# A convolution stage whose order over tiles and chunks is changed, and a third tile normalized from x

## The chip, the cores and the metric

One Trainium2 chip, a program on 8 NeuronCores, each with its own prompt and 16 of the 128 sample sequences; the cores exchange nothing. The metric is the device time of the slowest core in microseconds, as the median of several runs.

## The reference

A decoder trunk of two layers on rows of 1024 channels. Each layer, cut to what matters here:

```python
h = rmsnorm(x, norm1_g); z = h @ w_in                 # za zg zp gate_a gate_b, 1024 each
a = za * sigmoid(zg)
a, new_conv = causal_dwconv(a, prev_conv, conv_dw)    # 31 taps per channel
a = silu(layernorm(a + conv_b)) @ w_conv_out
p, new_pool = multiscale_pool(zp, prev_pool, pos0)    # trailing means of 2, 4, 8, 16, minus zp
p = einsum(p by groups, w_pool) * pool_scale
x = x + (sigmoid(gate_a) * a + sigmoid(gate_b) * p) @ w_out
up = causal_dwconv(rmsnorm(x, norm2_g) @ w_up, prev_ffn, ffn_dw)    # 3 taps
x = x + (gelu(g) * v) @ w_down
```

A final RMSNorm follows. Prompts start with 16 meta tokens and zero state; the samples are 8 new rows each behind given states (30 rows of a, 15 of zp, 2 of up), and the new states are outputs too.

## The kernel before

Channels lie on the partitions, in 8 chunks of 128; tokens lie along the free dimension. A core has 2064 prompt and 128 sample tokens, done in two groups that pass through both layers one after the other. Group 0 has two tiles of 510 tokens; group 1 has two of 510 and a third of 152 (24 prompt tokens and the samples). g, l, c and t.idx number group, layer, chunk and tile; p is a chunk of the pooling branch, which runs from 7 down to 0.

The kernel is written by hand as one program for each engine; what runs on an engine runs in the written order, and engines meet at semaphores (`wait_ge(S[name], key)`). TensorE takes its PSUM banks from a ring of six with `take()`, which waits until the last user of the bank has read it (`freed`); banks 6 and 7 serve sums of norms, layer norm sums and, at the start of a stage, the second tile's chunk 0.

A convolution stage (one for each group and layer, so four) starts on TensorE with, for each tile in turn, za and zg of chunks 0 and 1 (L436 to L452, called four: row chunk kc of h in the outer loop, each behind the norm of that row chunk) and then the pooling products zp of chunks 7 and 6 (L454 to L458). After that comes a loop over c = 2..7: za and zg of chunk c for all tiles, the depthwise convolution `conv(c - 2)`, zp of chunk 7 - c.

The depthwise convolution runs on TensorE too (L477), as matmuls of 32 by 32 diagonal blocks on `shift`, a copy of a's chunk that holds its 128 channels at four shifts. `shifted()` (L648) makes it with 16 DMAs, each of 32 partitions: for chunk 0 eight from SP and eight from ScalarE's queue, for the others all from SP. They need `glu` of that chunk for all tiles: ScalarE's sigmoid of zg (`gate`, L690) and VectorE's multiply with za (`gated`, L985), which also keeps output tails (`tailA`). In group 1 they need `fsa` too: `past_samples()` (L937) puts the samples' states from `sconv` into the chunk, after both `sconv` and `spool` have landed. These are loaded by GpSimd (L1325 to L1327, with `sffn`) once the last down projection is through. VectorE's `past_a(c)` (L950) for c = 2 reuses chunk 0's buffer, so it waits for chunk 0's copies; `gated(2, t)` follows it and, for each tile, `window(7, t)`, the trailing sum of the pooling branch.

ScalarE's `pooled()` (L705) copies zp from PSUM to `zext`. At the start of a stage ScalarE does for each tile: the gates of chunks 0 and 1, the two pooled copies; then its eight DMAs of `shift`. During group 1's first stage it also issues the stores of group 0's y from x (L774, four per tile, `store_chunk`) and, later, the loads of x for group 1 (L794).

While group 0's last down projection runs (`down_units`, 16 units of one output chunk and tile, 22 matmuls each), group 1's first norm is made ahead. x still holds group 0, so its tokens come into `xahead`, a buffer for one tile at a time: SP loads a tile when the norm of the one before is done (L1398 to L1402). At unit `ahead_unit(t)` ScalarE squares the 8 chunks, TensorE sums them over channels (`norm_sum`, L408) and ScalarE makes the root; a unit later VectorE writes h. The third tile's columns of x are used by no tile of group 0 and are loaded during layer 1 (L1395).

GpSimd issues all weight loads in a fixed plan into six slots, each when the sixth block before is used up, and multiplies `act` in the up projection.

Of the kernel before, what the change touches and what calls it, by code (L numbers as in the profile page):

```python
# [305 lines left out]
    return b[:, 0:t.n] if len(t.segs) == 1 else wins(b[:, 0:t.n], 8, 0, 8)  # L306


def mix_units(G):

    return [(2 * q + cc, t) for q in (3, 2, 1, 0) for t in G.tiles for cc in range(2)]
# [52 lines left out]

def ahead_unit(t):

    return (4, 9, 12)[t.idx]


def store_chunk(k):  # L370

    return 2 + k


def load_unit(t, k):
# [8 lines left out]
def pe_program(K):  # L384
    nc, pe, S, bk = K.nc, K.pe, K.s, K.bk
    freed = {}
# [38 lines left out]
    for G in GROUPS:  # L425
        g, t0 = G.idx, G.tiles[0]
        for l in range(DEPTH):


            if (g, l) == (0, 0):  # L430
                for c in range(NCH):
                    norm_sum("n1", G, l, c, t0)
            wa, wg, wz = weight("za", g, l, 0), weight("zg", g, l, 0), None
            for t in G.tiles:

                four = [(take((nm, g, l, c, t.idx), 6 + (nm == "zg") if (t.idx, c) == (1, 0) else None), nm, w, c)  # L436
                        for c in (0, 1) for nm, w in (("za", wa), ("zg", wg))]
                for kc in range(8):
                    pe.wait_ge(S["hn"], ("n1", g, l, t.idx, kc))
                    for b, nm, w, c in four:  # L440
                        ins = nc.tensor.matmul(K.bank[b][:, 0:t.n], lhsT=w[:, kc, 128 * c:128 * (c + 1)], rhs=K.h[:, kc, t.lo:t.lo + t.n],  # L441
                                               start=(kc == 0), stop=(kc == 7))
                        if kc == 7:
                            ins.then_inc(S[nm].hit((g, l, c, t.idx)), 1)

                    for _ in range(2):
                        if kc > 2 and pend:
                            norm_sum(*pend.pop(0))
                while pend:
                    norm_sum(*pend.pop(0))  # L450
                for b, nm, w, c in four:
                    freed[b] = (S["glu" if nm == "za" else "sga"], (g, l, c, t.idx))  # L452
                wz = wz or weight("zp", g, l, 3)
                for p in (7, 6):  # L454
                    i = (g, l, p, t.idx)
                    b = take(("zp",) + i)
                    dense(b, wz, p % 2, K.h, t, "zp", i)
                    freed[b] = (S["zx"], i)  # L458
                if (g, l, t.idx) == (0, 0, 0):
                    for c in range(NCH):  # L460
                        norm_sum("n1", G, l, c, G.tiles[1])

            def conv(c):

# [192 lines left out]
def act_program(K):  # L657
# [44 lines left out]
    for G in GROUPS:  # L702
        g, t0 = G.idx, G.tiles[0]
        for l in range(DEPTH):
# [35 lines left out]
            for t in G.tiles:  # L740
                if (g, l) == (0, 0):
                    for c in range(3 * t.idx, NCH):
                        act.wait_ge(K.xpart[t.idx][c // 2], 0)
                        square_x("n1", G, l, c, t)
                    root("n1", G, l, t)
                for c in (0, 1):
                    gate("zg", "a", "sga", "glu", (g, l, c, t.idx), t.n)
                if (g, l, t.idx) == (0, 0, 0):

                    for c in range(3):  # L750
                        act.wait_ge(K.xpart[1][c // 2], 0)
                        square_x("n1", G, l, c, G.tiles[1])
                if l > 0 and t.idx == 0:
                    for t2 in G.tiles[2:]:
                        root("n1", G, l, t2)
                for p in (7, 6):
                    pooled(p, t)

            act.wait_ge(S["fha"], (g, l, 0))
            if G.has_s:  # L760
                act.wait_ge(S["fsa"], (g, l, 0))
            act.wait_ge(S["glu"], (g, l, 0, G.end))
            shifted(nc.scalar, S["rina"], (g, l), K, G, 0, (2, 3))
            act.wait_ge(S["pin"], "vecs")
            for c in range(2, NCH):
                for t in G.tiles:
# [115 lines left out]
            for u, (d, t) in enumerate(down_units(G, l)):  # L882
                for t2 in GROUPS[g + 1].tiles if l + 1 == DEPTH and not G.last else []:
                    if u == ahead_unit(t2):

                        act.wait_ge(S["xain"], t2.idx)
                        for c in range(NCH):
                            square(("n1", g + 1, 0, t2.idx, c), K.xa[:, c, 0:t2.n], t2.n, "sq")
                        root("n1", GROUPS[g + 1], 0, t2)
                if t.idx < 2:  # L890
                    act.wait_ge(S["xd"], (g, l, d, t.idx))
                    square_x(kind, G, nl, d, t)
                    if d == NCH - 1:
                        root(kind, G, nl, t)
# [9 lines left out]
def dve_program(K):  # L904
# [70 lines left out]
    for G in GROUPS:  # L975
        g = G.idx
        for l in range(DEPTH):
# [95 lines left out]
            for t in G.tiles:  # L1073

                late = G.tiles[t.idx + 1] if l > 0 and t.idx < G.end else None
                if (g, l) == (0, 0):
                    norm("n1", G, l, t)
                if late:
                    norm_part("n1", G, l, late, range(4 if t.idx == 0 else NCH))
                for c in (0, 1):  # L1080
                    gated(c, t)
                if late and t.idx == 0:
                    norm_part("n1", G, l, late, range(4, NCH))
                if (g, l, t.idx) == (0, 0, 0):
                    for c in (0, 1):
                        past_a(G, l, c)
                        matrices(G, l, c)
            if G.has_s:
                for c in (0, 1):
                    past_samples(G, l, K.aext[c], 30, K.sconv[:, c, :], "fsa", (g, l, c))  # L1090
                    past_samples(G, l, K.zext[1 - c], 15, K.spool[:, 7 - c, :], "fsz", (g, l, 7 - c))
            for c in (0, 1):
                keep_a(c)

            for c in range(2, NCH + 2):
                p = 9 - c
                if c < NCH:
                    past_a(G, l, c)
                    if G.has_s:
                        past_samples(G, l, K.aext[c % 2], 30, K.sconv[:, c, :], "fsa", (g, l, c))  # L1100
                for t in G.tiles:
                    if c < NCH:
                        gated(c, t)
                    window(p, t)
                if c < NCH:
                    keep_a(c)
                keep_z(p)
# [124 lines left out]
            for u, (d, t) in enumerate(down_units(G, l)):  # L1232
# [4 lines left out]
                if ahead:  # L1237
                    for t2 in GROUPS[g + 1].tiles:
                        if u == ahead_unit(t2) + 1:
                            dve.wait_ge(S["xain"], t2.idx)  # L1240
                            norm("n1", GROUPS[g + 1], 0, t2, ahead=True)
                if (kind == "n1" or not G.last) and t.idx == 1 and d >= 6:
                    norm_part(kind, G, nl, G.tiles[0], (0, 1) if d == 6 else range(2, NCH))
                elif kind == "fin" and G.last and t.idx == 1 and d in (4, 5):
# [13 lines left out]
def pool_program(K):  # L1258
# [53 lines left out]
    for i, (tag, _, _) in enumerate(K.plan):  # L1312
# [7 lines left out]
        if (kind, q) == ("za", 1) and GROUPS[g].has_s:  # L1320
# [3 lines left out]
                pool.wait_ge(S["dn"], (pg, pl_, NCH - 1, GROUPS[pg].end))  # L1324
            P_.dma_start(out=K.sconv[:].rearrange("p c n -> p (c n)"), in_=K.ap["state_conv"][l]).then_inc(S["stin"].hit(("c", l)), 16)  # L1325
            P_.dma_start(out=K.spool[:].rearrange("p c n -> p (c n)"), in_=K.ap["state_pool"][l]).then_inc(S["stin"].hit(("p", l)), 16)
            P_.dma_start(out=K.sffn[:].rearrange("p c n -> p (c n)"), in_=K.ap["state_ffn"][l]).then_inc(S["sfin"].hit(l), 16)  # L1327
        load_weight(i)
    while done[0] < len(units):
# [4 lines left out]
def sp_program(K):  # L1334
# [27 lines left out]
    for G in GROUPS:  # L1362
        g = G.idx
        for l in range(DEPTH):
# [25 lines left out]
            elif l + 1 == DEPTH:  # L1390
# [4 lines left out]
                        nc.sync.dma_start(out=K.x[:, :, t.lo:t.lo + t.n], in_=a["tokens"][:, xcols(N, t)].rearrange("p (c n) -> p c n", n=t.n)  # L1395
                                          ).then_inc(K.xin[t.idx].hit(N.idx), 16)
                sp.wait_ge(S["am"], (g, l, NF - 1, G.end))
                for t in N.tiles:  # L1398
                    if t.idx > 0:
                        sp.wait_ge(S["hn"], ("n1", N.idx, 0, t.idx - 1, NCH - 1))  # L1400
                    nc.sync.dma_start(out=K.xa[:, :, 0:t.n], in_=a["tokens"][:, xcols(N, t)].rearrange("p (c n) -> p c n", n=t.n)
# [96 lines left out]
```

## Time and profile before

| | |
|---|---|
| median of 3 runs | 2270.41 us (2269.27 to 2272.85) |
| profiled execution, its own time | 2270.02 us |
| its span, slowest core | 2269.0 us |
| span of the eight cores | 2256.7 to 2269.0 us |
| mean granted TensorE clock | 0.973 to 0.977 |
| TensorE matmul busy | 2099.1 us, 93% |
| VectorE, ScalarE, GpSimd busy | 1267.3, 898.3, 392.1 us |
| DMA | 212.06 MB, 93 GB/s |

The profile is of one execution. Its stages lie at about 21 to 300 us, 530 to 800, 1056 to 1377 and 1651 to 1974 (convolution and merge, for group 0 layers 0 and 1, then group 1), each followed by the up and down projections. A granted clock of 1.00 is 2.4 GHz and 0.50 is 1.2 GHz. PE is the matmul side of TensorE.

### The profile page before, as it was taken

What the parts mean: (1) busy time and instruction counts of PE and PEld (TensorE: products, weight loads), DVE (VectorE), ACT (ScalarE), POOL (GpSimd) and SP (SyncE); (2) the same over time, 40 slices, a digit from 0 to 9 for tenths busy, and PEclk for the clock granted to TensorE, in tenths of its full rate; (3) what the DMA queues carried; (4) which work ended last, traced back from release to release, by engine and by line L of the source; (5) the groups of instructions that cost most, each with busy time, mean ns of one, the idle gap of its engine ahead of it and who ended that gap; (6) DMA issues with size and microseconds to landing.
All of it is one profiled execution on the core that took longest, in us unless ns stands there. A gap on an engine that the chain in (4) does not pass through costs nothing.

```text
span 2269.0 us, 39827 instructions; the slowest of 8 cores (2256.7 to 2269.0 us)
## 1 busy us (share of the span) xinstructions
PE 2099.1 (93%) x13440; PEld 1018.8 (45%) x13440; DVE 1267.3 (56%) x2360; ACT 898.3 (40%) x1775; POOL 392.1 (17%) x529
## 2 busy tenths in 40 slices
PE   5898999998998999997798899999979979999996
PEld 2343444443443444433454445555535534455553
DVE  3545477723646487623564548885137455588823
ACT  3235255512234255432235525553123363365511
POOL 1000024410000034400000002443000000044410
PEclk9999999999998999999899999999999999999998
DMA  7743444435652544445885243333376533333334
GB/s 145 177 100 62 75 75 75 73 67 113 153 107 41 84 80 80 80 116 99 190 190 131 66 74 60 72 57 72 73 142 146 132 57 67 57 57 59 71 74 93
DMA packets 82358, 212.06 MB, mean 93 GB/s; under 512 B 16272, under 2 KB 32400, under 8 KB 81808
## 3 DMA queue, kind: packets, MB, share of 16 engines
q0 software_dynamic: 38880, 133.71, 33.7%
q1 hardware_dynamic: 37392, 64.65, 11.1%
q10 hardware_dynamic: 5888, 11.16, 1.6%
q8 instruction: 113, 1.85, 0.3%
q14 instruction: 85, 0.70, 0.1%
HBM read 285.42 MB, written 16.78 MB: 133 GB/s over the span
## 4 chain that ended last, share of the span: by engine, by line
PE 81%; DVE 6%; issue 4%; ACT 4%; DMA 3%; ACTq 1%; DVEq 0%; SPq 0%; POOL 0%; POOLq 0%
PE bank L577 29%; PE bank L419 27%; PE bank L624 14%; PE bank L477 6%; PE bank L441 3%; DMA shift<-aext 2%; PE bank L408 2%; ACT sg L697 1%; ACTq L653 1%; DVE wsum L1148 1%; PE bank L491 1%; DVE sg L1171 1%; DMA xahead<-tokens 1%; DVE f L1148 1%; ACT sq L666 1%
## 5 line engine op out<-in xcount | busy, mean ns | idle before, releaser
L577 PE MATMUL bank<-h,wslot 128*128 128x512 bf16 x2816 | 616.1, 379 | 4.2 <-DVE x L1190 2.7
L419 PE MATMUL bank<-h,wslot 128*128 128x510 bf16 (+1 forms) x2880 | 576.2, 352 | 10.6 <-ACT sg L697 8.0
L577 PEld LDWEIGHTS bank<-h,wslot 128*128 128x128 bf16 x2816 | 271.3, 98 | 327.3 <-issue 6.1
L419 PEld LDWEIGHTS bank<-h,wslot 128*128 128x128 bf16 x2880 | 262.0, 98 | 298.2 <-issue 37.9
L1214 DVE SCALAR_TENSOR_TENSOR accg<-bank,fw,accg 128x510 f32<-128x510 f32 (+1 forms) x440 | 293.7, 668 | 102.4 <-ACT accg L872 101.9
L624 PE MATMUL bank<-act,wslot 128*128 128x510 bf16 (+1 forms) x1760 | 338.0, 349 | 0.0
L1295 POOL TENSOR_TENSOR act<-acc,gl 128x510 bf16<-128x510 f32 (+1 forms) x220 | 246.2, 1119 | 397.6 <-ACT gl L854 351.1
L1214 DVE SCALAR_TENSOR_TENSOR acc<-bank,fw,acc 128x510 f32<-128x510 f32 (+1 forms) x440 | 292.6, 665 | 11.5 <-ACT acc L872 11.0
L697 ACT ACTIVATE sg<-bank 128x510 f32<-128x510 f32 (+1 forms) x240 | 125.4, 531 | 296.3 <-PE bank L419 188.3
L666 ACT ACTIVATE sq<-x 128x510 bf16<-128x510 f32 (+1 forms) x176 | 97.7, 571 | 361.6 <-DVE x L1236 261.1
L624 PEld LDWEIGHTS bank<-act,wslot 128*128 128x128 bf16 x1760 | 160.9, 98 | 160.6 <-issue 1.6
L1236 DVE TENSOR_TENSOR x<-bank,x 128x510 f32<-128x510 f32 (+1 forms) x80 | 49.0, 614 | 271.4 <-PE bank L624 271.4
L872 ACT ACTIVATE accg<-bank,fw 128x510 f32<-128x510 f32 (+1 forms) x220 | 139.7, 635 | 141.7 <-PE bank L577 141.7
L1281 POOL DMA_DIRECT2D wslot<-w_in x80 | 42.5, 537 | 838.5 <-PE bank L419 654.3
L477 PE MATMUL bank<-shift,dcv 128*32 128x510 bf16 (+2 forms) x3072 | 136.6, 332 | 40.1 <-DVE aext L993 24.3
L419 PE MATMUL bank<-pm,wslot 128*128 128x510 bf16 (+1 forms) x800 | 172.7, 349 | 0.0
L872 ACT ACTIVATE acc<-bank,fw 128x510 f32<-128x510 f32 (+1 forms) x220 | 137.7, 626 | 72.8 <-PE bank L577 71.7
L419 PE MATMUL bank<-cs,wslot 128*128 128x510 bf16 (+1 forms) x640 | 135.8, 356 | 11.2 <-ACT cs L817 9.9
L854 ACT ACTIVATE gl<-accg 128x510 f32<-128x510 f32 (+1 forms) x220 | 123.9, 563 | 52.7 <-DVE accg L1214 52.6
L477 PEld LDWEIGHTS bank<-shift,dcv 128*32 128x32 bf16 x3072 | 68.8, 99 | 109.7 <-issue 62.2
L1162 DVE SCALAR_TENSOR_TENSOR pm<-sg,bank 128x510 bf16<-128x510 f32 (+1 forms) x80 | 46.5, 608 | 117.0 <-PE bank L419 94.2
L408 PE MATMUL bank<-sq,onesD 128*128 128x510 bf16 (+1 forms) x200 | 68.9, 359 | 44.3 <-ACT sq L666 42.0
(93 smaller groups left out, 1607.2 us busy)
## 6 DMA issues: line engine op xcount, KB each, us to landing
wslot<-w_up POOLq DMA_DIRECT2D x88, 512.0 KB, 6.6
wslot<-w_in POOLq DMA_DIRECT2D x80, 512.0 KB, 7.2
shift<-aext SPq DMA_DIRECT2D x240, 105.1 KB, 3.1
wslot<-w_down POOLq DMA_DIRECT2D x32, 512.0 KB, 6.9
shift<-aext SPq DMA_DIRECT2D x240, 65.6 KB, 2.8
wslot<-w_conv_out POOLq DMA_DIRECT2D x16, 512.0 KB, 8.3
wslot<-w_out POOLq DMA_DIRECT2D x16, 512.0 KB, 7.4
wslot<-w_down POOLq DMA_DIRECT2D x16, 384.0 KB, 9.4
```

Source lines behind the costliest of these rows:

```text
L408: nc.tensor.matmul(K.bank[b][:, 0:t.n], lhsT=K.onesD[:, :], rhs=K.sq[sq_slot(K, i)][:, 0:t.n], start=(c == 0), stop=(c == NCH - 1)).then_i ...
L419: ins = nc.tensor.matmul(K.bank[b][:, 0:t.n], lhsT=w[:, kc, 128 * cc:128 * (cc + 1)], rhs=src[:, kc, t.lo:t.lo + t.n], start=(kc == 0), st ...
L441: ins = nc.tensor.matmul(K.bank[b][:, 0:t.n], lhsT=w[:, kc, 128 * c:128 * (c + 1)], rhs=K.h[:, kc, t.lo:t.lo + t.n], start=(kc == 0), stop ...
L477: ins = nc.tensor.matmul(cols(K.bank[b][32 * q:32 * q + 32, :], seg), lhsT=w[:, 4 * j + q, :], rhs=ext(r[:, q, :], G, 30, seg, 4 * j), sta ...
L577: return nc.tensor.matmul(K.bank[b][:, 0:2 + t.n if one else 10 * NWIN], lhsT=w[:, kc, 128 * cc:128 * (cc + 1)], rhs=rhs, start=(kc == 0), ...
L624: ins = nc.tensor.matmul(K.bank[b][:, 0:t.n], lhsT=w[:, kc % 8, 128 * (d % 2):128 * (d % 2 + 1)], rhs=K.act[:, kc, t.lo:t.lo + t.n], start ...
L666: nc.scalar.activation(out=K.sq[i % 3][:, 0:n], in_=src, func=AF.Square).then_inc(S[sig].hit(key[1:] if sig == "lsq" else key), 1)
L697: nc.scalar.activation(out=K.sg[k % 3][:, 0:n], in_=K.bank[bk.get((src,) + i, 0)][:, 0:n], func=AF.Tanh if half else AF.Sigmoid, scale=0.5 ...
L854: nc.scalar.activation(out=K.gl[k % 3][:, 0:t.n], in_=K.accg[bk.get(("accg",) + i, 0)][:, 0:t.n], func=AF.Gelu_apprx_tanh).then_inc(S["gl" ...
L872: nc.scalar.activation(out=tile_cols(dst, t), in_=up_cols(b, t, 0), func=AF.Identity, scale=K.fw[l][:, fc, 2:3]).then_inc(S[sig].hit(i), 1)
L1214: nc.vector.scalar_tensor_tensor(out=a, in0=up_cols(K.bank[bk.get((side,) + key, 0)], t, back), scalar=K.fw[l][:, fc, 2 - back:3 - back], ...
L1295: P_.tensor_tensor(out=K.act[:, f, t.lo:t.lo + t.n], in0=K.acc[K.bk.get(("acc",) + i, 0)][:, 0:t.n], in1=K.gl[K.bk.get(("gl",) + i, 0)][:, ...
```

## The change

At the start of a stage a tile now does chunk 0 alone; chunk 1 of all these tiles follows, and then their pooling products 7 and 6. The exception is the first tile where its norm alone is ready at the start (group 0, and layer 1 of group 1), which keeps the old order. ScalarE issues its part of chunk 0's copies before the gates of chunk 1. VectorE puts the samples' state into chunk 0 before it multiplies chunk 1, and makes the first trailing sum, `window(7, tile 0)`, before `past_a(2)`. The third tile of group 1 is squared and normalized from x, at units 6 and 7 and not 12 and 13, and has no load into `xahead`. The y stores of group 0 leave one chunk later, and `sffn` is loaded later, ahead of the weight block gb 3.

```diff
+def first_chunks(G, l, t):
+    return (0, 1) if t.idx == 0 and (G.first or l > 0) else (0,)
+def second_tiles(G, l):
+    return [t for t in G.tiles if len(first_chunks(G, l, t)) == 1]
 def ahead_unit(t):
-    return (4, 9, 12)[t.idx]
+    return (4, 9, 6)[t.idx]
 def store_chunk(k):
-    return 2 + k
+    return 3 + k
# TensorE
+            def pooled_first(t):
+                for p in (7, 6):
+                    i = (g, l, p, t.idx)
+                    wz = weight("zp", g, l, 3)
+                    b = take(("zp",) + i)
+                    dense(b, wz, p % 2, K.h, t, "zp", i)
+                    freed[b] = (S["zx"], i)
...
-                        for c in (0, 1) for nm, w in (("za", wa), ("zg", wg))]
+                        for c in first_chunks(G, l, t) for nm, w in (("za", wa), ("zg", wg))]
...
-                wz = wz or weight("zp", g, l, 3)
-                for p in (7, 6):
-                    i = (g, l, p, t.idx)
-                    b = take(("zp",) + i)
-                    dense(b, wz, p % 2, K.h, t, "zp", i)
-                    freed[b] = (S["zx"], i)
+                if len(four) == 4:
+                    pooled_first(t)
...
+            for t in second_tiles(G, l):
+                for nm, w, done in (("za", wa, "glu"), ("zg", wg, "sga")):
+                    i = (g, l, 1, t.idx)
+                    b = take((nm,) + i)
+                    dense(b, w, 1, K.h, t, nm, i)
+                    freed[b] = (S[done], i)
+            for t in second_tiles(G, l):
+                pooled_first(t)
# ScalarE
-                for c in (0, 1):
+                for c in first_chunks(G, l, t):
                     gate("zg", "a", "sga", "glu", (g, l, c, t.idx), t.n)
...
-                for p in (7, 6):
-                    pooled(p, t)
+                if t not in second_tiles(G, l):
+                    for p in (7, 6):
+                        pooled(p, t)
...
             shifted(nc.scalar, S["rina"], (g, l), K, G, 0, (2, 3))
+            for t in second_tiles(G, l):
+                gate("zg", "a", "sga", "glu", (g, l, 1, t.idx), t.n)
+            for t in second_tiles(G, l):
+                for p in (7, 6):
+                    pooled(p, t)
...
-                        act.wait_ge(S["xain"], t2.idx)
+                        if t2.idx > G.end:
+                            act.wait_ge(K.xin[t2.idx], g + 1)
+                        else:
+                            act.wait_ge(S["xain"], t2.idx)
                         for c in range(NCH):
-                            square(("n1", g + 1, 0, t2.idx, c), K.xa[:, c, 0:t2.n], t2.n, "sq")
+                            src = K.x[:, c, t2.lo:t2.lo + t2.n] if t2.idx > G.end else K.xa[:, c, 0:t2.n]
+                            square(("n1", g + 1, 0, t2.idx, c), src, t2.n, "sq")
# VectorE
-                for c in (0, 1):
+                for c in first_chunks(G, l, t):
                     gated(c, t)
...
             if G.has_s:
+                past_samples(G, l, K.aext[0], 30, K.sconv[:, 0, :], "fsa", (g, l, 0))
+            for t in second_tiles(G, l):
+                gated(1, t)
+            if G.has_s:
+                past_samples(G, l, K.aext[1], 30, K.sconv[:, 1, :], "fsa", (g, l, 1))
                 for c in (0, 1):
-                    past_samples(G, l, K.aext[c], 30, K.sconv[:, c, :], "fsa", (g, l, c))
                     past_samples(G, l, K.zext[1 - c], 15, K.spool[:, 7 - c, :], "fsz", (g, l, 7 - c))
...
+                if c == 2:
+                    window(p, G.tiles[0])
                 if c < NCH:
                     past_a(G, l, c)
...
-                    window(p, t)
+                    if (c, t.idx) != (2, 0):
+                        window(p, t)
...
-                            norm("n1", GROUPS[g + 1], 0, t2, ahead=True)
+                            norm("n1", GROUPS[g + 1], 0, t2, ahead=t2.idx <= G.end)
# GpSimd: the sffn load
+        if (kind, q) == ("gb", 3) and GROUPS[g].has_s:
             P_.dma_start(out=K.sffn[:].rearrange("p c n -> p (c n)"), in_=K.ap["state_ffn"][l]).then_inc(S["sfin"].hit(l), 16)
# SP: the loads of xahead
-                for t in N.tiles:
+                for t in N.tiles[:G.nt]:
```

## Rows read from the trace of the kernel before

**Rows 1.** Waits of PE: line, waited for, us in total, times, longest us.
```profile
PE bank L408 <- ACT sq L666: 42.0, 20, 9.8
...
PE bank L477 <- DVE aext L993: 24.3, 2, 12.6
PE bank L477 <- DMA shift<-aext: 15.1, 2, 7.6
```
**Rows 2.** Timeline, first stage: start us, us, engine, line, instructions, idle before and releaser.
```profile
40.82 5.37 DVE L916 SCALAR_TENSOR_TENSOR h<-x,vecs,f 128x510 bf16<-128x510 f32 x8 [5.35 <-ACT f L687]
...
52.96 17.14 SPq L653 DMA_DIRECT2D shift<-aext  x24
...
54.22 5.15 ACTq L653 DMA_DIRECT2D shift<-aext  x8
...
41.72 8.83 PE L441 MATMUL bank<-h,wslot 128*128 128x510 bf16 x32 [3.84 <-DVE h L916]
...
68.52 5.65 PE L477 MATMUL bank<-shift,dcv 128*32 128x510 bf16 x64 [7.65 <-DMA shift<-aext]
```
**Rows 3.** Timeline, second stage.
```profile
543.11 7.05 PE L441 MATMUL bank<-h,wslot 128*128 128x510 bf16 x32
...
567.98 5.10 PE L477 MATMUL bank<-shift,dcv 128*32 128x510 bf16 x64 [7.50 <-DMA shift<-aext]
...
551.29 18.13 SPq L653 DMA_DIRECT2D shift<-aext  x24
```
**Rows 4.** Windows: engines' busy us; the last three are clock, DMA share, GB/s.
```profile
557.00:560.00 3.00, 3.00 (x16) 1.36 (x14) 0.00 (x0) 0.60 (x1) 0.00 (x0) 1.00 0.99 212
560.00:564.00 4.00, 0.48 (x3) 0.00 (x0) 0.00 (x0) 0.60 (x1) 0.00 (x0) 1.00 1.08 262
564.00:568.00 4.00, 0.02 (x4) 0.05 (x7) 0.00 (x0) 0.00 (x0) 0.00 (x0) 0.52 1.05 299
```
**Rows 5.** Timeline, group 0's last down projection.
```profile
1023.27 0.38 SPq L1401 DMA_DIRECT2D xahead<-tokens  x1
...
1037.64 2.21 PE L408 MATMUL bank<-sq,onesD 128*128 128x152 bf16 x8 [9.81 <-ACT sq L666]
1039.70 3.24 PE L624 MATMUL bank<-act,wslot 128*128 128x510 bf16 x9
```
**Rows 6.** The instructions of line L1395: duration ns, first and last start us.
```profile
L1395 SPq DMA_DIRECT2D x<-tokens x1: 569/569/569, 655.7 to 655.7; - x1
```
**Rows 7.** Timeline, third stage.
```profile
1055.68 3.61 PE L441 MATMUL bank<-h,wslot 128*128 128x510 bf16 x16
...
1101.53 7.02 PE L477 MATMUL bank<-shift,dcv 128*32 128x510 bf16 x128 [11.69 <-DVE aext L993]
...
1066.86 1.28 DVE L993 TENSOR_TENSOR aext<-bank,sg 128x510 bf16<-128x510 f32 x2
...
1082.48 5.35 ACTq L653 DMA_DIRECT2D shift<-aext  x8
```
**Rows 8.** DMA issues between 1055 and 1105: KB each, us to landing.
```profile
spool<-state_pool POOLq DMA_DIRECT2D x1, 480.0 KB, 13.2
```
**Rows 9.** Timeline, fourth stage.
```profile
1665.21 7.04 PE L441 MATMUL bank<-h,wslot 128*128 128x510 bf16 x32 [0.68 <-ACT f L679]
...
1699.87 6.52 PE L477 MATMUL bank<-shift,dcv 128*32 128x510 bf16 x128 [12.62 <-DVE aext L993]
...
1669.60 1.08 ACT L725 ACTIVATE zext<-bank 128x510 bf16<-128x510 f32 x2 [2.59 <-DVE h L916]
...
1677.92 0.48 ACT L697 ACTIVATE sg<-bank 128x152 f32<-128x152 f32 x2 [1.52 <-PE bank L441]
...
1679.91 6.33 ACTq L653 DMA_DIRECT2D shift<-aext  x8
```
**Rows 10.** Convolutions of later chunks, from the chain (two tiles) and the timeline (three).
```profile
99.45 3.55 PE bank L477 x64
...
1719.27 4.38 PE L477 MATMUL bank<-shift,dcv 128*32 128x510 bf16 x128
```

More of the change, by code:

```diff
@@ L432, in pe_program @@
                     norm_sum("n1", G, l, c, t0)
-            wa, wg, wz = weight("za", g, l, 0), weight("zg", g, l, 0), None
+            def pooled_first(t):
[5 more added lines that the diff above has]
+                    freed[b] = (S["zx"], i)
+            wa, wg = weight("za", g, l, 0), weight("zg", g, l, 0)
             for t in G.tiles:
                 four = [(take((nm, g, l, c, t.idx), 6 + (nm == "zg") if (t.idx, c) == (1, 0) else None), nm, w, c)
-                        for c in (0, 1) for nm, w in (("za", wa), ("zg", wg))]
+                        for c in first_chunks(G, l, t) for nm, w in (("za", wa), ("zg", wg))]
                 for kc in range(8):
@@ L1239, in dve_program @@
                         if u == ahead_unit(t2) + 1:
-                            dve.wait_ge(S["xain"], t2.idx)
-                            norm("n1", GROUPS[g + 1], 0, t2, ahead=True)
+                            if t2.idx > G.end:
+                                dve.wait_ge(K.xin[t2.idx], g + 1)
+                            else:
+                                dve.wait_ge(S["xain"], t2.idx)
+                            norm("n1", GROUPS[g + 1], 0, t2, ahead=t2.idx <= G.end)
                 if (kind == "n1" or not G.last) and t.idx == 1 and d >= 6:
```

## Prediction

> **What bounds the kernel now.** I read the waits of TensorE first. It is busy 93% of the span, so its idle time is the only time that an edit can give back cheaply. Most of what it waits for sits at a few places [rows 1]: the sums of squares of a norm (L408, 42.0 us, the longest wait 9.8), and the depthwise convolution L477, which waits 24.3 us for a gated row (L993) and 15.1 us for its shifted copies. The reader is to see that the L477 waits are only four, one at the start of each convolution stage.
>
> Then the timeline of TensorE at those four starts, beside the other engines. In the first stage the convolution of chunk 0 starts at 68.52 after 7.65 us of idling, in the second at 567.98 after 7.50 [rows 2, 3]. Its copies had been issued from 52.96 and 551.29 on. The cause is in the order: both chunks of a tile and its two pooling products are done before the next tile's chunk 0, and the copies need chunk 0 of all tiles. In the third and fourth stage TensorE idles 11.69 and 12.62 us [rows 7, 9]. There the bank that conv(0) takes is freed by gated(2, tile 0), which stands behind past_a(2), which waits for the same copies. So the four waits, 39.5 us, are one thing: the copies of chunk 0 leave late, and the last lands 15 to 19 us after the first issue. While they fly the DMA engines are busy all the time [rows 4]. After the idling conv(0) runs at a lower granted clock (0.52 over 564 to 568, where the start of that wait is still at 1.00 [rows 4]): 5.65, 5.10, 7.02 and 6.52 us, where a later chunk takes 3.55 with two tiles and 4.38 with three [rows 10].
>
> The fifth place is the longest single wait: 9.81 us at 1037.64, where the sums of group 1's third tile stand behind the load of xahead issued at 1023.27 [rows 5]; that one buffer is free only when the second tile is normalized.
>
> **The third tile's norm.** Its tokens have been in x since about 660, issued at 655.7 by L1395 [rows 6], so from x there is nothing to wait for. Removed: 9.81 us, and the half clock behind it. The 9 matmuls after it take 3.24, of which some 0.15 is drain, where 9 at 0.2155 are 1.94: 1.15. Moved, not removed: 8 sums, 2.21 us on TensorE, now after unit 6. There ScalarE has the first three squares ready, so they cost no more. Its root must wait for the first tile's norm (DVE, unit 5), which ends about the time these sums end; the DVE norm of 2.4 us falls between units. The second tile's xahead load hangs on the first tile's norm, as before, and is not touched. Gain 11.0 (bounds 10 and 11.6).
>
> **First stage.** The second tile's chunk 0 starts at 41.72 as before. It is paced by DVE: 8 norm chunks in 5.37 from 40.82, the last at 46.2 [rows 2]. With two matmuls per row chunk instead of four TensorE ends near 46.9, not 50.4. Between there and the first issue 2.4 us pass now (50.55 to 52.96: table load, gate, multiply), so SP issues at 49.3; ScalarE, which had the pooling copies first (54.22), at 49.4. The work up to conv(0) is the same 64 matmuls after that: 46.9 + 64 x 0.2155 = 60.7, against 60.9 now. ScalarE's 8 issues (5.15) now delay its gate of chunk 1 to 55.2, DVE's multiply to 55.9; the bank of that is wanted at 57.3. Covered, by 1.4 us. Landing: what moves now before the last copy lands is 1.05 MB of copies (16 of 32 rows of 2,100 bytes), three weight blocks of 0.5 MB and some 0.6 MB of chunk 1's copies, 3.2 MB. After, chunk 1's copies start at 56 and only two weight blocks are surely ahead: 2.1 to 2.6 MB, which at 212 and then 262 GB/s [rows 4], with some 2 us of build-up, is 61 to 63 (an estimate). I take 62.0: 6.5 us gained, and 2.1 of slow clock (5.65 against 3.55): 8.6. Bounds: 3.4 if the landing moves just as the issue does, 9.7 if nothing is left.
>
> **Second stage.** Chunk 0 of the second tile ends 543.1 + 3.5 = 546.6, where four products ended at 550.0. With 1.3 us to the issue as now, that is 547.9 against 551.29. TensorE reaches conv(0) at 560.5 as before; the same volumes land at 560.5 to 562.6. I take 561.5: 6.5, and 1.5 of clock: 8.0. Bounds 3.4 and 9.0.
>
> **Third stage.** Times from TensorE's start of the stage (1055.68, conv(0) now at +45.85 [rows 7]). Chunk 0 of all tiles: 3.6, 7.1, 8.1. DVE is held by the last final norm until +11.2 as now (1066.86). Chunk 0 takes it to +13.3; then the first past_samples. Its wait is for state_pool, which lands 13.2 us after issue, at about +14.3 [rows 8]; today 12 us lie between that landing and its use, so this wait is new, and the state_ffn load no longer stands behind it and ahead of the weights. The copies leave at about +14.2, now at +26.8. TensorE goes on with chunk 1 to +16.7 and then wants for zp(7, tile 0) a bank. Counting the ring of six over both groups, that is the bank of za(1, tile 0), freed by its gate and multiply. ScalarE is issuing until 14.2 + 5.35 = 19.6, plus 0.6 and 0.65 and the wake-up: +21.3. **A new stall of 4.6 us.** Behind it: zp of three tiles (7.9) and chunk 2 (8.1): +37.3. The copies, 1.7 MB with 1.0 MB of new weights and what is left of the older ones, land by +30, and gated(2, tile 0) is then bound by chunk 2 itself. So 45.85 - 37.3 = 8.55. Clock: 7.02 against 4.38 is 2.7 regained, of which I give 1.0 back for the new stall (bounds nothing and 2.7: in the wait of the second stage the clock is still 1.00 over 560 to 564 and about half over 564 to 568 [rows 4]): 10.2. Bounds 5 and 12.5.
>
> **Fourth stage.** ScalarE's pooling copies of tile 0 stand behind the third tile's norm and end at 1670.7; table load 1.3 and gate 0.6 bring it to the third tile's gate at 1672.6. From that gate to the issue 2.0 us pass now (1677.92 to 1679.91 [rows 9]), so the copies leave at 1674.6, and ScalarE is done issuing (6.33) at 1680.9. TensorE from 1665.2: 3.5 + 1.0 + 3.5 + 1.0, zp of the second tile 3.5 = 1677.9; zp(7, tile 2) takes the bank of za(1, tile 1), free at 1682.6: stall 4.7. Then 1.0 + 8.1 = 1691.7, now 1699.87: 8.1. The copies should land by 1688. Clock 2.1 less 1.0, and a later 0.3: 9.5. Bounds 4.5 and 12.
>
> **The rest.** window(7, tile 0), 4 us of DVE, moves ahead of the wait for the copies, where DVE idles. The y stores leave a chunk later, the last at chunk 6; the loads of x that wait for them come after chunk 7, with 16 us of TensorE work between. The state_ffn load costs POOL an issue where it waits for a weight slot, and is used only in the up projection. All 0, of either sign below 1.
>
> **Sum.** 11.0 + 8.6 + 8.0 + 10.2 + 9.5 = 47.3. From the profiled execution's 2270.0 that is 2222.7; the median lies 0.4 higher, so 2223.
>
> **Rivals.**
> *The copies stay bound by shared engines.* Against my lighter volume: the landing of chunk 0 may keep its distance from the issue, as three queues are served together. For it: DMA share is at 1.0 [rows 4]. Then stages one and two gain 3.4 each and half of the clock, 4.4 and 4.1, 8.1 less together. Three: 14.3 + 17.6 = +31.9, still hidden. Four: 1674.6 + 18.6 + 1.4 = 1694.6, 3 less. 2234. The Trainium skill (DMA: Bandwidth & Descriptors, Queues, rings and completion order) says each DMA engine takes turns between the queues that have work, a packet each; by that rule alone ScalarE's part of the copies shares with weights and chunk 1, and the sum would be this rival's; no row here tells the queues apart, so whether the trace agrees stays open until the landings are seen.
> *Only the third tile's norm pays.* The new stalls in stages three and four (or a late state_pool) grow by 8 us each (16), and stages one and two gain as in the rival above (8): 2247; with nothing gained in any of the four stages 2270 - 11 = 2259.
> *Slower: ScalarE's issues.* They now stand between the gates of chunk 0 and 1, so each microsecond goes to TensorE once the 1.4 us of cover is gone. 32 issues at 0.65 to 0.8; a full queue could hold them. All gain is gone at 0.7 + 47/32 = 2.2 us each; at 2.6 the time is 2284. The four bursts of 5.15 to 6.33 us for 8 speak against it.
> *No change.* If the gains came back elsewhere as waits. From conv(0) on TensorE is without gaps, so little speaks for it.
>
> **Numbers.** Forecast 0.66 (its own range 2214 to 2231), shared engines 0.14, norm alone 0.11, slower 0.04, no change 0.02, better than 2214 0.03. The lower end takes all bounds in favour (no stall clock, faster issues): 2213. The upper takes in the first rival with its own spread: 2241. A change under 0.2% (4.5 us) can hardly be told from none: faster 0.94, same 0.02, slower 0.04.
>
> **What would show it.** Sums of the third tile near 992 with no wait; first copies near 49.3 and 547.9; conv(0) near 62 and 561.5, then in the third stage 37 us and in the fourth 27 us after the starts named; waits of 4 to 5 us at L419 for L993 ahead of zp in stages three and four; conv(0) back to 3.6 and 4.4 us. Wrong if L477 still waits for copies over 3 us in stages one and two, or if the new stalls pass 8 us.

## Result and profile after

The changed kernel takes 0.9838 of the time before, with a 95% interval of 0.9815 to 0.9862. That is 37 us less. The executions that count took 2233.5 and 2235.6 us; in the other two of the four the cores of one die ran at a lower clock, so they are left out, and the plain median of 2318.3 is no measure of the change. The forecast was 2223, its range 2213 to 2241: the sign and about four fifths of the gain came, and 11 us did not.

The profiled execution took 2233.48 us, its span is 2232.4. First the waits of TensorE in it (line, waited for, us in total, times, longest), which answer to [rows 1]. The lines have moved: L418, L429, L460, L500 and L647 are the L408, L419, L441, L477 and L624 of before. L676 is the L653 (copies), L689 the L666 (squares), L720 the L697 (gate), L949 the L916 (norm) and L1026 the L993 (gated row). In the runs below the gated row is also L997 or L1031.

```profile
PE bank L418 <- ACT sq L689: 31.6, 19, 10.0
...
PE bank L500 <- DMA shift<-aext: 8.9, 2, 4.7
PE bank L429 <- DVE aext L1026: 7.9, 3, 4.0
```

Three things are to be seen. The sums' waits fell from 42.0 to 31.6; the convolution's wait for a gated row, 24.3 us, is gone from L500; and it comes back in part at L429, 7.9 us, as a wait ahead of an earlier product. The wait for copies fell from 15.1 to 8.9 only.

The timeline of TensorE and the queues in the first stage, to set beside [rows 2] (start, us, engine, line, instructions, idle before and its releaser):

```profile
42.25 5.50 PE L460 MATMUL bank<-h,wslot 128*128 128x510 bf16 x16 [3.84 <-DVE h L949]
...
66.65 5.27 PE L500 MATMUL bank<-shift,dcv 128*32 128x510 bf16 x64 [4.67 <-DMA shift<-aext]
...
50.60 18.52 SPq L676 DMA_DIRECT2D shift<-aext  x24
50.61 6.13 ACTq L676 DMA_DIRECT2D shift<-aext  x8
```

And in the second stage, beside [rows 3]:

```profile
540.55 3.60 PE L460 MATMUL bank<-h,wslot 128*128 128x510 bf16 x16
...
562.16 4.99 PE L500 MATMUL bank<-shift,dcv 128*32 128x510 bf16 x64 [4.23 <-DMA shift<-aext]
...
545.72 18.04 SPq L676 DMA_DIRECT2D shift<-aext  x24
545.72 5.73 ACTq L676 DMA_DIRECT2D shift<-aext  x8
```

The first copies leave 2.9 and 3.0 us sooner after the start of the second tile and of the stage than before. Conv(0) starts 16.1 and 16.4 us after them, about as it did before (15.6 and 16.7). The chain of waits names the last copy, issued at 56.13 and landed 10.4 us later.

What the DMA engines moved between the first issue and the start of conv(0) in the first stage, before:

```profile
DMA packets 1573, 3.19 MB, mean 205 GB/s; under 512 B 421, under 2 KB 421, under 8 KB 1572
```

And after (for the queues: packets, MB, share of the 16 engines' time; q0 carries GpSimd's weights, q1 SP's copies, q10 ScalarE's):

```profile
DMA packets 1580, 3.20 MB, mean 200 GB/s; under 512 B 425, under 2 KB 425, under 8 KB 1579
...
q0 software_dynamic: 432, 1.57, 57.7%
q1 hardware_dynamic: 763, 1.08, 25.0%
q10 hardware_dynamic: 384, 0.54, 9.7%
```

The volume ahead of the last landing has not fallen. All three weight blocks (issued at 50.0, 51.7 and 55.2) and 0.54 MB of chunk 1's copies are still in it. The weights took 58% of the engines' time for half of the bytes.

Group 0's last down projection, beside [rows 5]: the third tile's sums now stand at 986, with 0.44 us of waiting.

```profile
986.11 0.36 PE L418 MATMUL bank<-sq,onesD 128*128 128x152 bf16 x3
986.91 1.24 PE L418 MATMUL bank<-sq,onesD 128*128 128x152 bf16 x5 [0.44 <-ACT sq L689]
```

The third stage, beside [rows 7]:

```profile
1037.35 1.88 PE L460 MATMUL bank<-h,wslot 128*128 128x510 bf16 x8
...
1058.01 18.63 PE L429 MATMUL bank<-h,wslot 128*128 128x510 bf16 x96 [4.00 <-DVE aext L1026]
1076.57 4.39 PE L500 MATMUL bank<-shift,dcv 128*32 128x510 bf16 x128
...
1050.98 5.39 ACTq L676 DMA_DIRECT2D shift<-aext  x8
...
1056.48 1.27 ACT L720 ACTIVATE sg<-bank 128x510 f32<-128x510 f32 x3 [10.31 <-issue]
```

And the fourth, beside [rows 9]:

```profile
1638.18 4.95 PE L460 MATMUL bank<-h,wslot 128*128 128x510 bf16 x32 [0.47 <-ACT f L702]
...
1654.73 12.02 PE L429 MATMUL bank<-h,wslot 128*128 128x152 bf16 x64 [3.62 <-DVE aext L1026]
1666.68 4.38 PE L500 MATMUL bank<-shift,dcv 128*32 128x510 bf16 x128
```

ScalarE's gates of chunk 1 follow its eight issues, and TensorE waits for the first of them. The products behind that wait take 18.6 us where they would take 16.0, because the clock falls. Windows of the third stage (busy us of PE, PEld, DVE, ACT and POOL, then the granted clock, DMA share and GB/s):

```profile
1054.00:1056.00 2.00, 0.01 (x1) 0.00 (x0) 0.00 (x0) 0.00 (x0) 1.06 (x2) 1.00 1.02 215
1056.00:1058.00 2.00, 0.00 (x0) 0.02 (x1) 0.83 (x3) 1.27 (x3) 0.00 (x0) 0.62 1.06 258
1058.00:1060.00 2.00, 1.99 (x5) 0.72 (x6) 1.57 (x8) 0.00 (x0) 0.00 (x0) 0.50 1.10 248
```

A clock of 0.50 is the 1.2 GHz level, one of 1.00 the 2.4 GHz level.

Where the 36.6 us of span came from, between the same instructions of both traces:

| stretch | before | after | gained | forecast |
|---|---|---|---|---|
| first stage: second tile's chunk 0 to end of conv(0) | 32.5 | 29.7 | 2.8 | 8.6 |
| second stage: first product to end of conv(0) | 40.6 | 37.2 | 3.4 | 8.0 |
| end of that to the start of the third stage (the third tile's norm) | 482.6 | 470.2 | 12.4 | 11.0 |
| third stage: start to end of conv(0) | 52.9 | 43.6 | 9.3 | 10.2 |
| fourth stage: start (1651.2 and 1624.3) to end of conv(0) | 55.2 | 46.7 | 8.5 | 9.5 |
| all between and after | | | 0.2 | 0 |

### The profile page after: what moved, and what is told of

It is laid out like the page before. It is cut to its first block, busy times and chain, and to the rows that moved or that the text cites. A ratio compares the mean times of both kernels' runs of the same rounds, so it can differ in the third digit from the quotient of the medians.

```text
span 2232.4 us, 39811 instructions; the slowest of 8 cores (2221.3 to 2232.4 us)
## 1 busy us (share of the span) xinstructions
PE 2101.2 (94%) x13440; PEld 1020.0 (46%) x13440; DVE 1267.6 (57%) x2360; ACT 899.3 (40%) x1775; POOL 392.0 (18%) x529
## 4 chain that ended last, share of the span: by engine, by line
PE 83%; DVE 5%; ACT 4%; issue 4%; DMA 2%; ACTq 1%; DVEq 0%; SPq 0%; POOL 0%; POOLq 0%
PE bank L600 30%; PE bank L429 29%; PE bank L647 14%; PE bank L500 6%; PE bank L460 2%; PE bank L418 2%; ACT sg L720 1%; DMA shift<-aext 1%; ACTq L676 1%; DVE wsum L1189 1%; PE bank L514 1%; DVE sg L1212 1%; DVE f L1189 1%; ACT sq L689 1%; ACT L833 1%
## 5 line engine op out<-in xcount | busy, mean ns | idle before, releaser
L429 PE MATMUL bank<-h,wslot 128*128 128x510 bf16 (+1 forms) x2992 | 602.6, 355 | 17.0 <-DVE aext L1026 7.9
L600 PEld LDWEIGHTS bank<-h,wslot 128*128 128x128 bf16 x2816 | 271.3, 98 | 327.1 <-issue 5.8
L429 PEld LDWEIGHTS bank<-h,wslot 128*128 128x128 bf16 x2992 | 274.6, 99 | 319.0 <-issue 52.7
L647 PE MATMUL bank<-act,wslot 128*128 128x510 bf16 (+1 forms) x1760 | 336.8, 348 | 0.0
L720 ACT ACTIVATE sg<-bank 128x510 f32<-128x510 f32 (+1 forms) x240 | 126.0, 532 | 315.7 <-PE bank L429 211.6
L689 ACT ACTIVATE sq<-x 128x510 bf16<-128x510 f32 (+1 forms) x184 | 99.8, 560 | 361.9 <-DVE x L1277 259.4
L647 PEld LDWEIGHTS bank<-act,wslot 128*128 128x128 bf16 x1760 | 160.7, 98 | 159.7
L429 PE MATMUL bank<-pm,wslot 128*128 128x510 bf16 (+1 forms) x800 | 174.4, 351 | 0.0
L429 PE MATMUL bank<-cs,wslot 128*128 128x510 bf16 (+1 forms) x640 | 134.8, 354 | 11.2 <-ACT cs L846 9.9
L500 PE MATMUL bank<-shift,dcv 128*32 128x510 bf16 (+2 forms) x3072 | 131.4, 324 | 9.7 <-DMA shift<-aext 8.9
L1026 DVE TENSOR_TENSOR aext<-bank,sg 128x510 bf16<-128x510 f32 (+2 forms) x96 | 49.9, 539 | 129.5 <-ACT sg L720 129.4
L429 PEld LDWEIGHTS bank<-pm,wslot 128*128 128x128 bf16 x800 | 73.3, 98 | 72.6 <-issue 4.5
## 6 DMA issues: line engine op xcount, KB each, us to landing
shift<-aext SPq DMA_DIRECT2D x240, 65.6 KB, 2.8
```

The costliest lines, as they stand in the source:

```text
L500: ins = nc.tensor.matmul(cols(K.bank[b][32 * q:32 * q + 32, :], seg), lhsT=w[:, 4 * j + q, :], rhs=ext(r[:, q, :], G, 30, seg, 4 * j), sta ...
L600: return nc.tensor.matmul(K.bank[b][:, 0:2 + t.n if one else 10 * NWIN], lhsT=w[:, kc, 128 * cc:128 * (cc + 1)], rhs=rhs, start=(kc == 0), ...
L647: ins = nc.tensor.matmul(K.bank[b][:, 0:t.n], lhsT=w[:, kc % 8, 128 * (d % 2):128 * (d % 2 + 1)], rhs=K.act[:, kc, t.lo:t.lo + t.n], start ...
L689: nc.scalar.activation(out=K.sq[i % 3][:, 0:n], in_=src, func=AF.Square).then_inc(S[sig].hit(key[1:] if sig == "lsq" else key), 1)
L720: nc.scalar.activation(out=K.sg[k % 3][:, 0:n], in_=K.bank[bk.get((src,) + i, 0)][:, 0:n], func=AF.Tanh if half else AF.Sigmoid, scale=0.5 ...
L1026: ins = nc.vector.tensor_tensor(out=ext(ae, G, 30, seg, 0), in0=cols(ba, seg), in1=cols(s, seg), op=ALU.mult)
```

## The experiments

Two theories were held against each other for the first two stages. Shared engines: the last copy lands when the bytes that the three queues have in flight together are through. Own latency: issue and transfer of 16 copies take 16 us by themselves, whatever else flies. For the third and fourth stage the question was whether the new stall is ScalarE's issuing. Each time is set beside the kernel before run on the same chip. So a distance from the changed kernel is the difference of two ratios, and each ratio's interval is some 3 to 7 us to either side.

**One part alone: the third tile's norm.** The kernel before, with only the edits of this part (VectorE's wait and its `norm` call are changed to match):

```diff
-    return (4, 9, 12)[t.idx]
+    return (4, 9, 6)[t.idx]
...
+                            src = K.x[:, c, t2.lo:t2.lo + t2.n] if t2.idx > G.end else K.xa[:, c, 0:t2.n]
...
-                for t in N.tiles:
+                for t in N.tiles[:G.nt]:
```

> The kernel before with only the third tile of group 1 normalized from x, at units 6 and 7. Theory of the prediction: 9.8 us of wait and some 1.2 of slow clock go, and the third stage starts 11 to 12.4 us earlier after the start of the down projection (the changed kernel shows 12.4); nothing else moves: 11 to 13 us under the kernel before, 2257 to 2260. Rival (the change's whole gain is this part, and the rest only moves waits): then the changed kernel's further 23 us would be found here too, 2235 or so.

Measured: ratio 0.9946 (0.9929 to 0.9963), 12 us less, as expected. Its waits for copies and gated rows at the stage starts are those of before, as in the third stage:

```profile
1091.80 7.24 PE L477 MATMUL bank<-shift,dcv 128*32 128x510 bf16 x128 [12.01 <-DVE aext L997]
```

So this part is worth 12 of the 37 us. The other 25 are left for the order of the stage with its small parts, by difference; they were not run alone.

**Weights held.** In the changed kernel GpSimd waits for chunk 0's copies before it loads the blocks of chunks 4 and 5:

```diff
+        if (kind, q) == ("za", 2):
+            pool.wait_ge(K.rin[0], (g, l, 0))
+            pool.wait_ge(S["rina"], (g, l))
         gate_before(i)
```

> The changed kernel, with GpSimd's weight loads of the start of each stage (blocks for chunks 4 and 5) held until chunk 0's copies have landed. Theory shared engines: the landing of chunk 0's copies is set by the bytes that the three queues have in flight together, so without 1 to 1.5 MB of weights they land 5 to 6 us earlier; conv(0) of stages one and two waits under 1 us (now 4.7 and 4.2), and its clock is full: 5 to 6 us gained in each, the total about 11 under the changed kernel, near 2223. Theory own latency: the copies take about 16 us from first issue to last landing by their own issue and transfer, whatever else flies: no change in the landing, total within 2 us of the changed kernel.

Measured: ratio 0.9835 (0.9818 to 0.9851), nothing gained in all. But conv(0) has no wait left in either stage and runs at full clock. First the copies issued between 49 and 57.5 us, in the changed kernel and then with the weights held (duration of an issue in ns, first and last start; time to landing):

```profile
L676 ACTq DMA_DIRECT2D shift<-aext x8: 597/608/1624, 50.6 to 56.1; - x8
...
DMA to landing us min/median/max: 7.3/8.7/10.4
```
```profile
L676 ACTq DMA_DIRECT2D shift<-aext x8: 597/600/738, 50.0 to 54.6; - x8
...
DMA to landing us min/median/max: 2.1/2.3/2.7
```

A copy that took 8.7 us beside the weight loads takes 2.3 without them. With the weights held the last of chunk 0's copies lands 8 us after the first issue, where it took 16. Own latency is refuted. The gain then goes to waits at later chunks, 8.0 us in the first stage and 4.4 in the second, with a slower convolution behind the long ones, here in the timeline of TensorE:

```profile
60.90 3.62 PE L500 MATMUL bank<-shift,dcv 128*32 128x510 bf16 x64
...
75.76 3.62 PE L500 MATMUL bank<-shift,dcv 128*32 128x510 bf16 x64 [0.38 <-DMA shift<-aext]
...
97.90 6.30 PE L500 MATMUL bank<-shift,dcv 128*32 128x510 bf16 x64 [7.66 <-DMA shift<-aext]
...
594.15 5.31 PE L500 MATMUL bank<-shift,dcv 128*32 128x510 bf16 x64 [4.40 <-DMA shift<-aext]
```

SP's queue shows what stands ahead of chunk 2's copies in the first stage: the copies of the old states from DRAM to DRAM, 1.9 MB, issued at 69.2.

**Chunk 1's copies held.** In the changed kernel:

```diff
+                if c == 1:
+                    sp.wait_ge(K.rin[0], (g, l, 0))
+                    sp.wait_ge(S["rina"], (g, l))
                 sp.wait_ge(S["fha"], (g, l, c))
```

> The changed kernel, with SP's copies of chunk 1 held until chunk 0's have landed. Shared engines: some 0.5 MB less ahead of the last landing, so 2 to 3 us earlier in stages one and two, and 4 to 7 us less in total; conv(1) is still 14 us behind and doesn't wait. Own latency: landing unchanged, total unchanged within 2 us.

Measured: ratio 0.9892 (0.9863 to 0.9922), some 12 us slower than the changed kernel. In the first stage conv(0) still waits 4.06 us and starts 15.3 us after the first issue (16.0 in the changed kernel), so without 0.5 MB of chunk 1's copies those of chunk 0 land only 0.7 us sooner. The shared engines' 2 to 3 us and 4 to 7 us less in total were missed, and so was the other theory's unchanged total. Holding the copies costs waits of 11.2 us at conv(2) of the first two stages (6.8 and 4.4).

**One gate ahead of the issues.** In group 1 of the changed kernel, ScalarE gates chunk 1 of the first of the later tiles before it issues, and skips that tile in the loop behind:

```diff
+            early = second_tiles(G, l)[0].idx if G.has_s else -1
+            for t in second_tiles(G, l):
+                if t.idx == early:
+                    gate("zg", "a", "sga", "glu", (g, l, 1, t.idx), t.n)
             act.wait_ge(S["fha"], (g, l, 0))
```

> The changed kernel, where in group 1 ScalarE does the gate of chunk 1 of the first of the later tiles before it issues its copies, not after. Theory issue in front of gate: the waits at L429 for L1026 (4.0 us in the third stage, 3.6 in the fourth) are bank waits for that gate, so they shrink to about 1 and 0, and TensorE keeps full clock behind them (2.6 and 2.9 us). In the third stage conv(0) comes 5 us earlier. In the fourth the copies' landing, 17.4 us after issue, takes over as the limit: conv(0) stays within 1 us of its place, with a wait of 5 to 6 us ahead of it, so the total gains only 4 to 6. Rival (the stall is the bank ring itself or the state load, not ScalarE's issues): waits and total unchanged.

Measured: ratio 0.9819 (0.9805 to 0.9834), a median of 2233.1 beside a kernel before that ran at 2274.6 there: by the ratios 4 us under the changed kernel, with intervals that overlap. The stall shrinks as the theory has it. The third stage, then the fourth:

```profile
1058.95 12.59 PE L429 MATMUL bank<-h,wslot 128*128 128x510 bf16 x80 [1.05 <-DVE aext L1031]
1072.49 4.38 PE L500 MATMUL bank<-shift,dcv 128*32 128x510 bf16 x128 [0.95 <-DVE aext L1031]
...
1650.21 8.09 PE L429 MATMUL bank<-h,wslot 128*128 128x510 bf16 x48 [2.55 <-DVE aext L1031]
1664.30 7.20 PE L500 MATMUL bank<-shift,dcv 128*32 128x510 bf16 x128 [5.99 <-DVE aext L1031]
```

The stall of 4.00 is 1.05 and the clock behind it full. In the fourth stage the stall only moves: to the next gate (2.55), and then to the copies' landing, and conv(0) starts 30.6 us after the second tile's chunk 0, where the changed kernel has 28.5. Expected was its place within 1 us and no stall. It also takes 7.20 us and not 4.38, so it ends 4.9 us later there, which takes back the 4.5 us that the third stage gained. What the 4 us of the ratio are, if they are any, is therefore not shown.

**Weights held, old states' copies moved.** To the edit of the weights is added that SP issues the old states' copies behind the stage's last shift copies:

```diff
-                if G.first and c == 1:
...
+            if G.first:
+                nc.sync.dma_start(out=a["ncs_old"][l], in_=a["old_conv"][l]).then_inc(S["scopy"].hit(("c", l)), 16)
+                nc.sync.dma_start(out=a["nps_old"][l], in_=a["old_pool"][l]).then_inc(S["scopy"].hit(("p", l)), 16)
```

> The changed kernel with the weights held as in the run that gained nothing, and the copies of the old states moved behind the stage's last shift copies. Theory: the 8.0 and 4.4 us that conv waited for its copies in chunks 1 and 2 of stages one and two came from the old states' copies (issued ahead of chunk 2's copies in SP's queue) meeting the held weights; with them away both waits go and the gain of conv(0) stays: 12 to 14 us under the changed kernel, 2220 to 2223. Rival (held weights alone collide with chunk 1's and 2's copies): waits of 4 us or more stay, total near 2235.

Measured: ratio 0.9782 (0.9760 to 0.9804), a median of 2222.0, some 13 us under the changed kernel. No wait of L500 for a copy is left in the first two stages. The first of them:

```profile
60.59 3.62 PE L500 MATMUL bank<-shift,dcv 128*32 128x510 bf16 x64
75.01 3.62 PE L500 MATMUL bank<-shift,dcv 128*32 128x510 bf16 x64
89.43 3.62 PE L500 MATMUL bank<-shift,dcv 128*32 128x510 bf16 x64
```

So the weights set the landing of chunk 0's copies, and with the weights held it was the old states' copies that turned the gain into waits. In the changed kernel itself the two waits for copies, 8.9 us, are those of conv(0), so there the old states' copies cost no wait. Moving them alone was not run.

**All three edits.**

> The changed kernel with three edits together: weights of the stage start held until chunk 0's copies have landed, the copies of the old states (DRAM to DRAM, 1.9 MB in each of the first two stages) issued after the stage's last shift copies, and one gate of chunk 1 ahead of ScalarE's issues in group 1. Theory (landing set by weights; stalls by issues; the later waits by the old states' copies): conv(0) without a wait and at full clock in all four stages, no later wait for copies: stages one and two give 7 and 5.5, the third 5, the fourth 6.5: 22 to 25 us under the changed kernel, 2208 to 2213. Rival (a stage has a floor set by DMA volume, so a transfer moved comes back as a wait at a later convolution): under 8 us gained.

Measured: ratio 0.9759 (0.9740 to 0.9778), 2216.5 us median (2215.1 to 2217.1), the fastest kernel of the study; some 18 us under the changed one, not 22 to 25. The first two stages gave what was expected (7.0 and 5.7 us to the end of conv(0)), and conv(0) stands 34.2 us after the start of the third stage (39.2 in the changed kernel) and 24.1 after the second tile's chunk 0 in the fourth (28.5). The third stage gave its 5 us, the fourth 4.4 and not 6.5: a wait of 2.11 us for the gate behind the issues is left there. Another part went to short waits for gated rows at a later chunk, 1.65 us in the third stage and 1.02 in the fourth. The third stage:

```profile
1045.49 12.71 PE L429 MATMUL bank<-h,wslot 128*128 128x510 bf16 x80 [1.48 <-DVE aext L1031]
1058.13 4.38 PE L500 MATMUL bank<-shift,dcv 128*32 128x510 bf16 x128
...
1082.75 10.35 PE L429 MATMUL bank<-h,wslot 128*128 128x510 bf16 x64 [1.65 <-DVE aext L1031]
```

In the two profiled executions the last norm's sums (L418) come 20.6 us earlier, but the end only 16.4: the last stores of y take 11.6 us behind VectorE's last instruction, 7.4 in the changed kernel. Over the cores this tail is 5.2 to 12.2 us here and 5.4 to 9.5 there, and why it differs stays open.

**Two small parts undone.** `sffn` loaded behind `spool` again, in the changed kernel:

```diff
-        if (kind, q) == ("gb", 3) and GROUPS[g].has_s:
```

> The changed kernel with the state_ffn load back behind state_pool. Theory of the prediction (it costs and gives nothing by itself): state_pool lands at the same +13 us of the third stage, the weights 2 us later but in time; total within 2 us of the changed kernel. Rival (it shares with the state loads and so delays chunk 0's copies): the first copies of the third stage leave 1 to 2 us later and land 1 to 2 us later, 2 to 4 us slower.

Measured: ratio 0.9834 (0.9812 to 0.9856), the same as the changed kernel; state_pool lands 11.9 us after issue in both, and the third stage's first copies leave 13.7 us after its start (13.6). So nothing is seen of the rival's delay of the copies. The total alone, at 5 us to either side, could not exclude it. And `window(7, tile 0)` back behind `past_a(2)`:

```diff
-                if c == 2:
-                    window(p, G.tiles[0])
...
-                    if (c, t.idx) != (2, 0):
-                        window(p, t)
+                    window(p, t)
```

> The changed kernel with window(7, tile 0) back behind past_a(2) and gated(2, tile 0). Theory: its 4 us of VectorE are then made after the landing, ahead of gated(2, tile 1), which frees a bank of conv(0) or zp in the third and fourth stage: 0 to 3 us there, nothing in the first two. Rival: nothing anywhere, VectorE catches up within conv(0).

Measured: ratio 0.9856 (0.9827 to 0.9884), 4 us slower by the middle values, but the interval holds the changed kernel. In its profiled execution cores 4 and 5 are some 25 us longer than the others, so they say nothing here. The other six span 2221.7 to 2232.0 us, as the cores of the changed kernel do (2221.3 to 2232.4). On four of the six (0, 1, 3 and 7) TensorE waits 1.1 to 1.7 us at L429 for a gated row in the fourth stage, some 36 us after the second tile's chunk 0. No core of the changed kernel waits there. That is within the 0 to 3 us expected; more is not shown.

## Why the prediction was right, and where it missed

**The third tile's norm** was right in kind and 1.4 us small: 12.4 in the trace, 12 alone. The wait of 9.81 and the slow clock are gone (the 9 matmuls take 2.10 us, not 3.24). One of two short waits of 0.66 in the neighbouring sums, which the text left out, went too.

**The order's first effect** was right in kind. The copies leave at 50.6 and 545.7. In the second stage 545.3 was forecast, counted from a start that is now 2.6 us earlier. In the first they leave 8.4 us after the second tile's start, not 7.6. The cover of ScalarE's late gate holds nearly: 0.29 us of wait at L429 in the first stage, none in the second.

**The landing in the first two stages** is the step that failed. It is 10.4 of the 10.7 us by which the sum was too large. The step said that less volume would be ahead of the last copy, 2.1 to 2.6 MB and not 3.2, so it would land at 62.0 and 561.5, with waits under 1.5 us. The waits are 4.67 and 4.23 us, over the 3 us that the prediction itself had named as the sign of being wrong. The volume is 3.20 MB, as before (3.19), because the third weight block and chunk 1's copies, which the step had let fall away in whole or in part, were still ahead. The last copy landed 15.9 and 16.3 us after the first issue (15.4 and 16.6 before).

Nor do bytes alone set the landing. Without 0.5 MB of chunk 1's copies it comes 0.7 us sooner; without the three weight blocks, 1.6 MB, 8 us sooner, and a copy takes 2.3 us and not 8.7. The estimate by GB/s had no term for that.

With the landing late, conv(0) ran at a lower clock again (5.27 and 4.99 us, not 3.6), and 3.6 us of clock had been counted as gain. So the two stages gave 2.8 and 3.4 us, the first outside its bounds of 3.4 to 9.7. The rival "the copies stay bound by shared engines" had it nearly, with 4.4 and 4.1. Its total of 2234 is the measured time, but in part by luck: its first two stages were 2.3 us too large and its fourth and the norm together 3.4 too small.

The Trainium skill (DMA: Bandwidth & Descriptors, Queues, rings and completion order) says that each DMA engine takes turns between the queues that have work. The landings agree in so far as ScalarE's and SP's copies wait for GpSimd's weights. No run shows the turns themselves, and by the 0.7 us SP's further copies delay chunk 0's little.

That the stated range held the result is owed to its upper end, 2241, which was set to take in this rival. The forecast's own range, 2214 to 2231, did not reach 2234.5.

**The new stall** in the third and fourth stage was right in place and cause, and a little large in size: 4.00 and 3.62 us at L429 for the gate behind the issues, forecast 4.6 and 4.7; the single gate moved ahead took it to 1.05 in the third. Conv(0) stands at +39.2 where +37.3 was forecast, and in the fourth stage 28.5 after the second tile's chunk 0 where 26.5 was. The 2 us are the term of the clock: I gave back 1.0 us for each stall, and the slow products behind them cost 2.6 and 2.9 (18.63 for 16.0, 12.02 for 9.15, the time of the same 64 products in the run with weights and old states moved). Against that conv(0) is back in full, at 4.39 and 4.38.

**The later copies** landed later than written in both stages: at +32.6 and not +30 in the third, where it stayed hidden, and at 1664.9 in the fourth, 17 us after issue and not by 1688 - 1674.6 = 13. That cost nothing only because stall and slow clock had put conv(0) just behind it, which the run with the gate ahead shows.

**The rest** agrees for the state_ffn load, as far as the measurement goes. The window's place is worth a wait of 1 to 2 us on some cores. The y stores had no run of their own.

**The slower rival** asked for 2.2 us an issue. The bursts of eight took 5.4 to 6.1 us, the longest single issue 1.62.

## What to carry to other kernels

Sending a transfer earlier gains only as far as its landing comes earlier. Look at what the other queues carry in the same stretch, count it again for the new order (here it did not fall), and hold back what has slack. Then follow what was held back, as it meets the next transfers in order (here DRAM copies ahead of chunk 2's). A DMA issue took its engine about 0.6 us here, and a burst of eight between two gates stalled TensorE by 3.6 to 4.0 us. Work that others wait for can go ahead of it, but only as long as the later copies still land in time: in the fourth stage that edit alone cost as much as it gained in the third.

## What the runs showed of the hardware

A copy of 65.6 KB within SBUF took 2.3 us to land with GpSimd's queue quiet, and 8.7 beside two or three weight loads of 512 KB on it. In that stretch the weights, 1.57 MB, took 58% of the DMA engines' time, and the copies, 1.62 MB, 35%.

Behind waits of nearly the same length the clock did not always fall. In the fourth stage the 64 products behind the wait take 9.15 us at full clock. The run with chunk 1's copies held (core 3), then the one with weights and old states moved (core 1):

```profile
1660.05 9.15 PE L429 MATMUL bank<-h,wslot 128*128 128x152 bf16 x64 [3.60 <-DVE aext L1026]
```
```profile
1641.67 12.02 PE L429 MATMUL bank<-h,wslot 128*128 128x152 bf16 x64 [3.53 <-DVE aext L1026]
```

In the third stage a wait of 4.57 us (weights and old states moved) was followed by 2.2 us of loss, one of 4.00 (the changed kernel) by 2.6. So the length of the wait alone does not say what it costs; what else decides is not shown.
